# Grouping the rounds of the dense input tiles: four rounds in one slot instead of one or two per slot

### What is the reference?

```
def block(args):                       # peer_ffn
    hc, ec, gc = args
    u = jnp.take(u_emb, ec, axis=0)
    a = jnp.einsum('cd,chkd->chk', hc, u, preferred_element_type=f32)
    w = (gc * jax.nn.gelu(a)).astype(hc.dtype)
    vv = jnp.take(v_emb, ec, axis=0)
    return jnp.einsum('chk,chkd->cd', w, vv).astype(hc.dtype)
```

### Which lines change?

`rounds_by(at)`, the number of dense rounds done ahead of slot `at`, is rounded down to a multiple of four. A slot then holds either no round or all four rounds of a tile (the transposes of tile i and the products of tile i - 1), in every third or fourth slot. The first rounds come at slot 36 in place of 33; PACK stays slot 146. TensorE, ScalarE and VectorE all take their place in the order from this function. Instructions and transfers are the same.

```
         def rounds_by(at):
 
-            return min(max(0, 7 * (at - PICKS) // 6), ROUNDS)
+            return min(max(0, 7 * (at - PICKS) // 6) // 4 * 4, ROUNDS)
```

### What did one profiled run look like?

The page is one execution under the profiler, slowest core; times in us unless marked ns, Lnnn a source line. Parts: engine busy times, 40 slices in busy tenths (PEclk is TensorE's granted clock), DMA queues, the critical chain, the costliest instruction groups (busy, mean ns, idle before and its releaser), DMA issues.

```text
span 1928.3 us, 31074 instructions
## 1 busy us (share of the span) xinstructions
PE 1696.0 (88%) x12212; PEld 1134.9 (59%) x12212; DVE 1271.6 (66%) x2449; ACT 509.6 (26%) x981; POOL 926.4 (48%) x712
## 2 busy tenths in 40 slices
PE   6999989999999999978888888888788988988855
PEld 5988878888998888845555554554343322322200
DVE  4536788887555469877587787878899444454521
ACT  6623556565534431122222222321000000000100
POOL 2022223332153024766565665657687755646662
PEclk9999999999999999989999999999555999999968
DMA  4578779988655759999999999999999999999998
GB/s 190 169 167 182 182 168 209 213 198 197 239 177 194 267 194 342 364 411 412 400 389 408 397 397 399 414 388 384 411 391 378 382 406 418 407 414 413 385 383 324
DMA packets 125905, 615.36 MB, mean 319 GB/s; under 512 B 31160, under 2 KB 31160, under 8 KB 60088
## 3 DMA queue, kind: packets, MB, share of 16 engines
q0 software_dynamic: 96768, 450.02, 64.9%
q1 hardware_dynamic: 29008, 163.57, 23.2%
HBM read 750.76 MB, written 2.10 MB: 390 GB/s over the span
## 4 chain that ended last, share of the span: by engine, by line
PE 39%; DMA 38%; DVE 9%; issue 8%; POOL 5%; ACT 1%; POOLq 0%; DVEq 0%; ACTq 0%; SPq 0%
DMA uv<-v_tab,eidT 21%; DMA uv<-u_tab,eid 15%; PE ps L1836 5%; DVE uv L1702 4%; PE ps L2174 4%; POOL uv L638 3%; PE ps L1753 3%; PE ps L1754 3%; PE ps L1755 3%; POOL uv L657 2%; PE ps L1841 2%; PE ps L2248 2%; DMA parts<-W 2%; PE ps L1843 2%; PE ps L1842 2%
## 5 line engine op out<-in xcount | busy, mean ns | idle before, releaser
L1702 DVE CUSTOM_DVE_ANT_0 uv<-uv,xn 128x2048 f32<-128x2048 f32 x256 | 586.3, 2294 | 307.2 <-DMA uv<-u_tab,eid 268.0
L657 POOL DMA_INDIRECT uv<-v_tab,eidT x256 | 432.7, 1690 | 203.0 <-PE ps L2174 115.9
L638 POOL DMA_INDIRECT uv<-u_tab,eid x256 | 314.6, 1229 | 346.8 <-DVE av L1702 140.8
L2174 PE MATMUL ps<-uv,late 128*32 128x512 f32 x2048 | 322.8, 710 | 175.2 <-DMA uv<-v_tab,eidT 162.3
L2203 PE MATMUL ps<-h2T,ring 128*128 128x256 f32 x1024 | 253.5, 392 | 0.0
L2174 PEld LDWEIGHTS ps<-uv,late 128*32 128x32 f32 x2048 | 46.7, 115 | 319.2 <-DMA uv<-v_tab,eidT 265.0
L2203 PEld LDWEIGHTS ps<-h2T,ring 128*128 128x128 f32 x1024 | 193.0, 199 | 26.0 <-issue 3.4
L1017 ACT ACTIVATE ring<-ps 128x512 f32<-128x512 f32 x128 | 76.3, 596 | 348.2 <-PE ps L2196 295.9
L1118 DVE TENSOR_TENSOR low_ring<-ring,wh 128x2048 fp32r<-128x2048 f32 x43 | 101.1, 2353 | 74.6 <-ACT wh L689 74.5
L606 POOL DMA_DIRECT2D parts<-W x80 | 70.4, 879 | 151.3 <-ACT parts L807 123.5
L987 ACT ACTIVATE ga<-av,st 128x16 f32<-128x16 f32 x16 | 4.9, 307 | 465.8 <-DVE av L1702 465.7
(11 more groups left out here) (363 smaller groups left out, 3081.1 us busy)
## 6 DMA issues: line engine op xcount, KB each, us to landing
ring<-W SPq DMA_DIRECT2D x61, 1024.0 KB
parts<-W POOLq DMA_DIRECT2D x160, 320.0 KB, 5.6
ring<-u_tab SPq DMA_DIRECT2D x32, 1024.0 KB
ring<-v_tab SPq DMA_DIRECT2D x32, 1024.0 KB
ring<-W SPq DMA_DIRECT2D x40, 384.0 KB, 5.4
xn<-x SPq DMA_DIRECT2D x4, 1024.0 KB, 7.9
uv<-u_tab,eid POOLq DMA_INDIRECT x256
uv<-v_tab,eidT POOLq DMA_INDIRECT x256
```

What stands on the lines that cost most here:

```text
L638: pool.indirect_dma_start(rows_to, None, u_tab, bass.IndirectOffsetOnAxis(ap=eid[:, p, i:i + 1], axis=0), bounds_check=E0 * NK - 1, oob_is ...
L657: pool.indirect_dma_start(rows_to, None, v_tab, bass.IndirectOffsetOnAxis(ap=eidT[:, p, r:r + 1], axis=0), bounds_check=last, oob_is_err=F ...
L1702: nc.vector.tensor_tensor_reduce(rows_in, rows_in, xn[:, T, :], 1.0, 0.0, ALU.mult, ALU.add, av[:, p % 2, i:i + 1]).then_inc(s_dot, 1)
L2174: ins = nc.tensor.matmul(ps[32 * n:32 * n + 32, j, :], zd[:, p % 2, 32 * r:32 * r + 32], rows_in[:, n * 512:(n + 1) * 512], start=(p == 4 ...
```

### How fast was the old version?

| | |
|---|---|
| time, median of 3 runs | 1929.18 us (1928.41 to 1930.54) |
| profiled execution | 1930.08 us, span 1928.3 us |
| PE / PEld busy | 1696.0 us (88%) / 1134.9 us (59%) |
| DVE / ACT / POOL busy | 1271.6 us (66%) / 509.6 us (26%) / 926.4 us (48%) |
| HBM over the span | 390 GB/s |
| chain that ended last | PE 39%, DMA 38%, DVE 9%, issue 8%, POOL 5% |

### Faster or slower?

New time over old: 1.0117, so slower.

The grouped kernel takes 1954.87 us, median of 6 runs (1944.02 to 1959.0), against 1929.14 us (1927.65 to 1931.52): a ratio of 1.0117, 95% interval 1.0092 to 1.0142, so 1.2% slower. The profiled execution took 1955.14 us, span 1953.3 us. The slots named above are off by one: the first rounds moved from slot 32 to slot 35 (not from 33 to 36), since a slot's rounds are those up to `rounds_by(at + 1)`; PACK is 146 in both.

A forecast was written before the change was run, and what follows sets the result against it. The prediction took the DMA engines to bound the dense input rounds. To 1929.2 us it added 5 us for a slightly lower DMA share, with no gain set against it, giving 1934 us, range 1920 to 1950 us.

The forecast's parts named there:

- the DMA engines set the pace of the stage: Dense input rounds: DMA share 0.99 at 397 GB/s, while TensorE is busy for 42.34 of 50 us.
- nothing is removed and that the block in front of the picks is the danger: Dense rounds: same instructions and bytes; picks blocked 10.7 us at one go, landed rows hold buffers, GpSimd waits in order.
- eight gathers in flight cover most of it: Dense rounds: gathers in flight hide most of the blocking; DMA share lower by about 0.01 over 495.4 us, +5 us.
- GpSimd already waits up to 9.3 us for a pick: GpSimd, issuing both gathers in order: already waits up to 9.3 us for a pick in the kernel before.
- a block takes 4 x 2.67 = 10.7 us: TensorE, dense rounds: a tile's four rounds block the picks for 10.7 us, where 2.7 to 5.3 us were blocked before.
- PE's work for a tile still fits: TensorE, dense rounds: 14.5 us of work for a tile fits barely into 15.5 us.
- VectorE waits for ScalarE once or twice: Dense rounds: gelu and gate weights stand behind ScalarE's turns in the blocks, so VectorE waits once or twice; no separate size.
- an uninterrupted run of picks could raise the rate and give 1919 us: Dense rounds: with longer load lead, 397 GB/s rises 2%, 495.4 us shrink by 10 us; chance of faster 0.20.

### Why was the prediction right or wrong?

The main cause: when all four rounds of a tile run in one slot, TensorE takes no pick for 8.8 to 10.7 us (9.5 us on average), the v buffers of rows that have landed stay taken, and GpSimd, which issues u and v gathers in one order, issues nothing. It stopped for over 4 us 16 times between 838 us and the end of the stage, 7.0 us on average and 9.9 us at most, where in the kernel before it did so once, for 4.3 us. The DMA engines bound this stage, and they run thin behind each stop: 337 GB/s on average in the 12 us that follow, 410 GB/s in the rest of the stage. Their mean from 850 to 1300 us fell from 401 to 385 GB/s. Over the 495.4 us in which the rounds ran before, that is by estimate 495.4 x (401 / 385 - 1) = 20.6 us of the 24.3 us by which the stage ends later; the kernel took 1954.87 us in place of 1929.14 us, a ratio of 1.0117 (1.0092 to 1.0142).

The points of the prediction:

- That the DMA engines set the pace of the stage: right. With half of the products left out and the rounds spread as before, the kernel changed by only -0.14%, at 402 GB/s, though TensorE had 55.7 us less work from 850 to 1300 us.
- That nothing is removed and that the block in front of the picks is the danger, by way of held buffers and a GpSimd that waits in order: right, and shown from both sides. Giving one v buffer in three or four back two picks later, with every engine's order as before, took 2012.72 us against 1932.67 us (353 GB/s). Shortening the block of the grouped kernel, by half of the products, took its ratio from 1.0117 to 1.0014; grouping by two rounds in place of four, with all of the work, took it to 1.0019.
- That eight gathers in flight cover most of it, so that the DMA share falls by about 0.01 and the time rises by 5 us: this is the step that failed, a term of the sum sized too small. The share fell by 0.03 and the rate by 4%, and the change cost 24 to 26 us, five times the term; 1954.87 us lies above the range that ended at 1950 us. The 0.01 was not worked out from a row. The gathers in flight covered only the first part of a stop: lined up at the ends of the 16 stops, the rate stays above 400 GB/s on average until 3 us before the end, and is 262 GB/s between 2 and 3 us behind it. The prediction had the numbers for a warning side by side: picks blocked for 10.7 us and 9.9 us of issues for GpSimd, in a tile of 15.5 us. It said that GpSimd could catch up only in part, and then charged 5 us that were not worked out from these numbers.
- That GpSimd already waits up to 9.3 us for a pick: the row is right, but the wait is not one of this stage at work. It runs from 822.4 to 831.8 us, across the first pick of the kernel before, where TensorE waited for the first dense tile. Inside the stage the longest stop was 4.3 us, so stops of 7 to 10 us were new there, and the 9.3 us did not show that the stage bears them.
- That a block takes 4 x 2.67 = 10.7 us: near, but too long. It took 8.9 us at full clock and up to 10.7 us where it began at half clock.
- That PE's work for a tile still fits: right. PE was busy for 433.5 us of the stage before (829 to 1347 us) and 428.9 us after (838 to 1372 us), 1696.0 and 1699.3 us over the whole kernel. TensorE waits more instead (for v rows 77.8 us before, 97.2 us after, from 800 to 1350 us).
- That VectorE waits for ScalarE once or twice: right in kind (from 800 to 1350 us 3.6 us once before, 9.0 us in two waits after), and TensorE's wait for VectorE's weights grew from 6.3 to 14.1 us. With ScalarE's gate work put ahead of the block the kernel took 1948.55 us, 1.0103 (1.0076 to 1.013), not told apart from the grouped kernel; VectorE's wait was still there (10.5 us). What it costs stays open, up to about 10 us by the intervals.
- That an uninterrupted run of picks could raise the rate and give 1919 us (itself 1 us below the stated range): it did not, the rate fell. A small gain there was: the first pick came 4.5 us earlier, since no tile had to be waited for ahead of it (9.0 us before).

One rival was not in the prediction. The granted clock of TensorE fell from 0.96 to 0.87 of full speed in the stage: after the longer waits the first picks and the first round of a block run at 1.2 GHz. Windows of the grouped kernel around a block that starts at 1248.6 us:

```profile
1239.00:1242.00 3.00, 0.24 (x4) 0.00 (x0) 2.90 (x5) 0.51 (x3) 2.39 (x3) 0.92 1.03 410
1242.00:1245.00 3.00, 1.94 (x8) 0.20 (x8) 1.42 (x7) 0.00 (x0) 2.39 (x3) 0.50 1.01 423
1245.00:1248.00 3.00, 1.30 (x8) 0.20 (x8) 2.51 (x4) 0.00 (x0) 2.69 (x2) 0.50 1.02 421
1248.00:1251.00 3.00, 3.00 (x12) 2.17 (x9) 2.86 (x6) 0.60 (x1) 2.39 (x3) 0.50 1.00 418
1251.00:1254.00 3.00, 3.00 (x15) 2.57 (x15) 2.86 (x9) 0.60 (x1) 2.20 (x2) 0.88 1.05 421
1254.00:1257.00 3.00, 3.00 (x20) 2.62 (x19) 3.00 (x2) 0.60 (x1) 0.00 (x0) 1.00 1.00 412
```

TensorE was busy for 0.24 of 3 us, then the granted clock was 0.50 (1.2 GHz) until 1251 us, and 1.00 (2.4 GHz) from 1254 us on, in the middle of the block. The Trainium skill, "TensorE: Matmul & The Clock Gate", Part 1, has the array at 1.2 GHz when it was idle and at 2.4 GHz when it was kept busy. The trace agrees. The clock is not what costs the time by itself: with the blocks shortened by half of their products the clock was lower still, 0.80, at a ratio of 1.0014, and with extra products that held it at 0.99 the loss stayed, 1.0106. It lengthens a block, though: one that began at half clock lasted 10.4 us, where one at full clock took 8.9 us. The extra products shortened the stops in all from 112.1 to 92.8 us, and 385 GB/s became 390. How much of the 25 us hangs on that stays open, since the extra products used the time that they kept fast. Open is also why grouping still costs about 0.3% when its blocks are short (1.0014 against 0.9986 with the rounds spread).

### What carries over to other kernels?

Work put in one piece on an engine that also frees DMA buffers has to be judged by its longest stretch, not by its sum. Set it beside two things of the stage as it is: the longest stop that the issuing engine already makes there (here 4.3 us, against blocks of 9.5 us), and how fast it can catch up. By estimate from the trace before, the two gathers of a slot and their gaps cost GpSimd 1.75 + 1.14 + 2 x 0.3 = 3.5 us, and a slot took 4.5 us; so it gains 1 us a slot, and a stop of 7 us takes some seven slots, two tiles, to make good. A wait that a row shows should be looked up in the timeline before it is taken as usual for the stage. Where the stop is too long, cut the piece in two: blocks of half the length gave back about five sixths of the loss here.

### What did the runs show of the hardware that had not been expected?

- The sum of GpSimd's waits for the two engines fell (157.3 to 142.8 us), while waits gathered into 16 stops of 7.0 us on average cost the kernel 25 us.
- The rate of the DMA engines fell late and came back late: still above 400 GB/s 3 us before the end of a stop of 7 us, lowest 2 to 3 us behind its end, back above 400 GB/s 12 us behind it (averages over the 16 stops).
- In this DMA-bound stage it matters much when buffers come free: 33 v buffers held two picks longer cost 80 us, 2.4 us each.
- At full clock, rounds back to back follow each other a little faster than rounds between picks: 2.17 us from one to the next inside a block (1187.45 to 1189.62 us in the grouped kernel), and 2.31 us from the start of a round to the next pick in the kernel before (1296.73 to 1299.04 us). Over the stage this did not show: PE's busy time for a round, added up over its products, is 2.67 us in both kernels ((253.5 + 87.8) / 128 and (255.7 + 86.3) / 128).
